# Low-rank products with 128 stationary columns, and new order tables, in a hybrid attention and RWKV-7 layer

## The diff under test

The four halves' products become products with 128 stationary columns: eight matmuls for a tile in place of sixteen, the same operands and the same banks. The order tables of TensorE, VectorE, ScalarE and GpSimd are replaced; the sets of steps are the same. In `PE_TILE`, `b0` and `b1` go ahead of `a0` and `a1`. The pattern of every engine is shown in full, the heads and tails are left out here (they are reordered in the same manner; the head of TensorE moves `rx` 0, `lb` 0 and `lakv` 0 forward).

```diff
 PE_TILE = [
-    ("a3", 0), ("b3", 0), ("tr_1", 0), ("as0", 0), ("b4", 0), ("a4", 0), ("tr_v", 1), ("a5", 0),
-    ("lb", 1), ("u0", 0), ("ln", 1), ("lora", 2), ("bu0", 0), ("a0", 1), ("b0", 1), ("ssq", 2), ("as1", 0), ("a1", 1),
- ("b1", 1), ("u1", 0), ("rx", 2), ("b2", 1), ("a2", 1), ("lakv", 1), ("bu1", 0),
-    ("tr_0", 1),
+    ("a3", 0), ("b3", 0), ("tr_1", 0), ("as0", 0), ("b4", 0), ("a4", 0), ("tr_v", 1), ("a5", 0), ("lb", 1),
+    ("u0", 0), ("ln", 1), ("lora", 2), ("bu0", 0), ("b0", 1), ("a0", 1), ("ssq", 2), ("as1", 0), ("b1", 1),
+    ("a1", 1), ("u1", 0), ("rx", 2), ("b2", 1), ("a2", 1), ("lakv", 1), ("bu1", 0), ("tr_0", 1),
 ]
 DVE_TILE = [
-    ("kt", 1), ("E0", 1), ("G0", 1), ("xw0", 2), ("st0", 0), ("ET0", 1), ("ssm", 2), ("aa0", 2), ("xw2", 2),
-    ("cs", 2), ("ET1", 1), ("dm", 2), ("t2", 2), ("kk", 2), ("ET2", 1), ("k2", 2), ("st1", 0), ("ET3", 1), ("ET4", 1),
-    ("at", 2),
+    ("ET3", 0), ("at", 1), ("ET4", 0), ("kt", 1), ("E0", 1), ("G0", 1), ("xw0", 2), ("aa0", 2), ("st0", 0),
+    ("ET0", 1), ("ssm", 2), ("xw2", 2), ("cs", 2), ("ET1", 1), ("dm", 2), ("t2", 2), ("kk", 2), ("k2", 2),
+    ("ET2", 1), ("st1", 0),
 ]
 ACT_TILE = [
-    ("Vtok", 2), ("pe", 2), ("R0", 1), ("TT", 1), ("ksq", 3), ("U0", 1), ("xw1", 3), ("LX0", 2), ("R1", 1),
-    ("aa1", 3), ("rw", 3), ("LX1", 2), ("U1", 1), ("e2", 3), ("pm", 3), ("LX2", 2), ("tw", 4), ("kb0", 2),
-    ("LX3", 2), ("kb1", 2), ("dpe", 3), ("LX4", 2),
+    ("pm", 2), ("LX4", 1), ("TT", 1), ("Vtok", 2), ("U0", 1), ("ksq", 3), ("xw1", 3), ("aa1", 3), ("LX0", 2),
+    ("R1", 1), ("rw", 3), ("LX1", 2), ("U1", 1), ("e2", 3), ("LX2", 2), ("kb0", 2), ("pe", 3), ("LX3", 2),
+    ("dpe", 3), ("R0", 2), ("tw", 4), ("kb1", 2),
 ]
 POOL_TILE = [
-    ("pcb", 1), ("kka", 1), ("bt", 1), ("kx", 2), ("Sd0", 0), ("rn", 2), ("aa2", 2), ("Sd1", 0), ("pca", 1),
-    ("dp", 2),
+    ("bt", 1), ("kx", 2), ("pca", 0), ("pcb", 1), ("Sd0", 0), ("Sd1", 0), ("rn", 2), ("aa2", 2), ("dp", 2),
+    ("kka", 2),
 ]
@@ lora(t)
                 for a in range(PAIRS):
-                    for half in range(2):
-                        c = slice(a * P + half * CHUNK, a * P + (half + 1) * CHUNK)
-                        ow = product(bank("lora_w")[rows(half), tile(a)], w2a2_s[0:64, c], tw[0:64, :])
-                        oa = product(bank(name)[rows(half), tile(a)], w2a2_s[64:P, c], zT[64:P, RWA, tile(t)])
+                    c = slice(a * P, (a + 1) * P)
+                    ow = product(bank("lora_w")[:, c], w2a2_s[0:64, c], tw[0:64, :])
+                    oa = product(bank(name)[:, c], w2a2_s[64:P, c], zT[64:P, RWA, tile(t)])
                 ow.then_inc(filled("lora_w"), 1)
                 oa.then_inc(filled(name), 1)
```

More of the change, by code:

```diff
@@ L79 @@
     ("proj", 9), ("proj", 10), ("lora", 0), ("proj", 11), ("ssq", 0), ("proj", 12), ("proj", 13), ("tr_v", 0),
-    ("proj", 14), ("proj", 15), ("rx", 0), ("proj", 16), ("proj", 17), ("proj", 18), ("ln", 0), ("lb", 0),
-    ("lora", 1), ("proj", 19), ("a0", 0), ("b0", 0), ("ssq", 1), ("a1", 0), ("b1", 0), ("tr_0", 0), ("lakv", 0),
-    ("a2", 0), ("b2", 0), ("rx", 1),
+    ("proj", 14), ("rx", 0), ("proj", 15), ("proj", 16), ("proj", 17), ("proj", 18), ("lb", 0), ("ln", 0),
+    ("lora", 1), ("proj", 19), ("a0", 0), ("b0", 0), ("ssq", 1), ("lakv", 0), ("a1", 0), ("b1", 0),
+    ("tr_0", 0), ("a2", 0), ("b2", 0), ("rx", 1),
 ]
 PE_TILE = [
[4 rows of a table removed]
[3 rows of a table added]
 ]
@@ L155 @@
 POOL_TAIL = [
-    ("pcb", 7), ("kka", 7), ("bt", 7), ("pca", 7), ("rt", 7), ("rk", 7), ("Sd0", 6), ("Sd1", 6), ("gg", 7),
+    ("bt", 7), ("pca", 6), ("pcb", 7), ("pca", 7), ("gg", 7), ("rt", 7), ("Sd0", 6), ("rk", 7), ("Sd1", 6),
     ("Sd0", 7), ("bv", 7), ("var", 7),
```

## The computation

```python
h = rms_norm(x, attn_norm_g[l])
z = h @ w_in[l]                                  # 1024 x 2560
zs = zr + (zr_prev - zr) * rwkv_mu[l]            # token shift
# the two low-rank products, each 64 -> 512
w_log = -softplus(-(w0 + tanh(xw) @ w2)) - 0.5   # decay
a = sigmoid(a0 + xa @ a2)                        # in-context rate
kk = xk * k_k                                    # then normalised for each head
k = xk * (1.0 + (a - 1.0) * k_a)
y = rwkv7_recurrence(r, exp(-exp(w_log)), k, v, -kk, kk * a)
# ... group norm, bonus, gate; x += concat([attn, y]) @ w_out; MLP; last norm
```

## Where the time went without the edit

| | before |
|---|---|
| median of three runs | 447.42 us |
| the profiled execution's own time | 448.91 us |
| its span on the slowest core | 447.2 us |
| spans of the eight cores | 443.6 to 447.2 us |
| PE busy | 414.5 us (93%), 6554 records |
| DVE / ACT / POOL busy | 316.4 / 246.1 / 166.0 us |
| chain that ended last | PE 55%, issue 27%, ACT 6%, DVE 5%, POOL 4% |

### Profiler output for the unedited kernel

The page is one execution under the profiler, slowest core; times in us unless marked ns, Lnnn a source line. Parts: engine busy times, 40 slices in busy tenths (PEclk is TensorE's granted clock), DMA queues, the critical chain, the costliest instruction groups (busy, mean ns, idle before and its releaser), DMA issues.

```text
span 447.2 us, 15135 instructions; the slowest of 8 cores (443.6 to 447.2 us)
## 1 busy us (share of the span) xinstructions
PE 414.5 (93%) x6554; PEld 356.1 (80%) x6554; DVE 316.4 (71%) x501; ACT 246.1 (55%) x410; POOL 166.0 (37%) x182
## 2 busy tenths in 40 slices
PE   6999999999999989988888898899998999999993
PEld 5787888888999878877778787777887788888882
DVE  1873945544698587685857576785489899999993
ACT  4951000000536166756566675657735888787871
POOL 3737886322377384644636262730210000000000
PEclk9799999999999999999999999999999999999998
DMA  7999112111051001222222221223146999999911
GB/s 219 326 268 278 40 47 53 57 44 53 35 122 18 3 3 46 58 51 51 52 51 52 50 69 47 61 51 74 50 142 170 292 327 341 336 320 321 335 53 47
DMA packets 17842, 56.06 MB, mean 125 GB/s; under 512 B 3952, under 2 KB 3952, under 8 KB 17776
## 3 DMA queue, kind: packets, MB, share of 16 engines
q1 hardware_dynamic: 17776, 55.09, 41.1%
HBM read 54.56 MB, written 0.52 MB: 123 GB/s over the span
## 4 chain that ended last, share of the span: by engine, by line
PE 55%; issue 27%; ACT 6%; DVE 5%; POOL 4%; DMA 1%; POOLq 0%; SPq 0%; ACTq 0%; DVEq 0%
PE bank L1633 16%; PE bank L1580 16%; PE bank L1557 6%; PE chain L1585 4%; PE bank L1552 3%; POOL rn L1041 2%; PE chain L1892 2%; ACT GX L656 2%; ACT VU L656 2%; PE chain L1866 1%; DVE w_lo L1244 1%; PE chain L1876 1%; PE chain L1580 1%; POOL wu_lo L957 1%; DMA w_raw<-in_w_units 1%
## 5 line engine op out<-in xcount | busy, mean ns | idle before, releaser
L1244 DVE TENSOR_TENSOR w_lo<-w_raw,w_hi 128x1024 fp32r<-128x1024 f32 x72 | 85.4, 1222 | 4.2 <-ACT w_hi L656 1.6
L656 ACT ACTIVATE w_hi<-w_raw 128x1024 fp32r<-128x1024 f32 x72 | 75.4, 1063 | 15.4 <-PE bank L1952 9.0
L656 ACT ACTIVATE wu_hi<-w_raw 128x1024 fp32r<-128x1024 f32 x20 | 20.9, 1055 | 80.6 <-PE bank L1580 58.9
L957 POOL TENSOR_TENSOR wu_lo<-w_raw,wu_hi 128x512 fp32r<-128x512 f32 (+1 forms) x20 | 43.2, 2163 | 57.1 <-ACT wu_hi L656 57.0
L656 ACT ACTIVATE GX<-bank 128x512 f32<-128x512 f32 (+1 forms) x80 | 39.9, 551 | 19.3 <-PE bank L1633 19.1
L1244 DVE TENSOR_TENSOR ET<-bank,level 128x256 f32<-128x256 f32 x80 | 30.0, 416 | 26.2 <-PE bank L1633 26.2
L1020 POOL TENSOR_TENSOR ss<-ss,neg_half 128x1 f32<-128x1 f32 (+1 forms) x3 | 2.8, 926 | 110.5 <-DVE ss L1535 92.1
L1633 PE MATMUL bank<-GX,ET 64*64 64x128 f32 (+1 forms) x1024 | 33.4, 260 | 3.7 <-DVE ET L1244 2.0
L1633 PE MATMUL bank<-ET,GX 64*64 64x64 f32 x1280 | 32.0, 220 | 3.0 <-ACT GX L656 2.0
L1198 DVE TENSOR_TENSOR z_tmp<-bank,rs1b 128x512 f32<-128x512 f32 x17 | 11.0, 687 | 31.5 <-PE bank L1580 31.5
L1633 PEld LDWEIGHTS bank<-ET,GX 64*64 64x64 f32 x1280 | 28.3, 134 | 6.2 <-ACT GX L656 4.3
(11 more groups left out here) (252 smaller groups left out, 1050.9 us busy)
## 6 DMA issues: line engine op xcount, KB each, us to landing
w_raw<-in_w_rest SPq DMA_DIRECT2D x56, 512.0 KB, 8.9
w_raw<-in_w_units SPq DMA_DIRECT2D x20, 512.0 KB, 10.2
w_raw<-in_w_rest SPq DMA_DIRECT2D x128, 64.0 KB, 2.3
xs<-in_x_t SPq DMA_DIRECT2D x8, 512.0 KB, 11.1
x<-in_x_own SPq DMA_DIRECT2D x1, 512.0 KB, 4.9
gf_s<-in_g_final SPq DMA_DIRECT2D x1, 512.0 KB, 6.7
out<-y_out SPq DMA_DIRECT2D x2, 256.0 KB, 2.2
w2a_s<-in_w2a SPq DMA_DIRECT2D x1, 256.0 KB, 14.9
```

Of the source, the lines that this page charges most:

```text
L656: return nc.scalar.activation(o, i, f, **kw)
L957: G.tensor_tensor(flat(wu_lo[n % UNIT_RING][:])[:, c], w_raw[n % RAW][:, c], flat(wu_hi[n % UNIT_RING][:])[:, c].bitcast(F32), ALU.subtrac ...
L1244: return V.tensor_tensor(o, a, b, op)
```

## On the chip

The kernel now needs 0.66% less time.

| | before | after |
|---|---|---|
| median of the timed runs | 447.42 us | 444.47 us |
| ratio, with its 95% interval | | 0.9934 (0.991 to 0.9959) |
| the profiled execution's own time | 448.91 us | 444.35 us |
| its span on the slowest core | 447.2 us | 442.5 us |
| spans of the eight cores | 443.6 to 447.2 us | 437.8 to 442.5 us |

The change takes 0.4 to 0.9% off: a small gain, clear of noise and well within 2%. In some executions, most of the last four experiments' among them, TensorE's clock fell on some cores; none of these enters a ratio, of those four experiments only stretches are compared and not whole times, and of the kernel before 20 executions are free of it.

A forecast was written before the change was run, and what follows sets the result against it. TensorE was taken to set the pace, busy 18.20 to 19.05 us of a 20.80 us middle tile. The sum was 447.4 - 0.4 (low-rank products) - 2 (order tables) = 445.0 us, range 440.5 to 450.5.

The forecast's parts named there:

- The low-rank products take as long as before, and at most 0.1 us a tile is saved in loads and issue: Low-rank step on TensorE: still eight groups, 0.88 us a tile; term put at 0, at most 0.1 us saved.
- The order tables save 1 to 3 us, through GpSimd's S_dec and pc moved ahead of rn, and nothing is lost in the head: Eight tiles: kka up to 1.3 us earlier, 0.1 to 0.4 us a tile saved; about nothing net in head and tail.
- What is left for the tables is the idle time of TensorE: Middle tile of 20.80 us: TensorE idles about 2 to 2.5 us, which the order tables could save.
- The way to slower, that products with 128 columns run one after the other: Low-rank step: 16 x 0.11 instead of 8 x 0.11 us, 0.88 us more a tile, about 454.5 us, still within 2%.

The follow-up runs named there:

- the last four experiments: Wide-products kernel plus eight tiny products, 32 start products (five tiles 98.2 us), or 32 waits; kernel before plus 32 start products (five tiles 99.4 us).
- two halves of this set: In the kernel before, TensorE's new table alone: 452.05 us, ratio 1.0105; the new tables of VectorE, ScalarE and GpSimd alone: 451.98 us, ratio 1.0108.

## Afterwards

### Why the number was right and the reason was not

The prediction said 445.0 us, faster by about 2.4 us, and 444.47 us was measured, faster by 2.95 us. Of its steps, one held as far as it went and the main one fell: the number came out by luck, as a gain that was put at almost nothing took the place of one that did not exist.

- *The low-rank products take as long as before, and at most 0.1 us a tile is saved in loads and issue.* The first half held: groups of records still start every 0.11 us, and the step takes 1.09 us against 1.03. The second half is the term that was mis-sized; the prediction put it at 0 and then took 0.4 us for it in its sum. With the wide products alone, all tables kept, the kernel took 443.01 us against 446.58 us (ratio 0.991, 0.9892 to 0.9927), 3.6 us instead of 0.4 us. **The main cause of the gain is the wide products, through the supply of TensorE's instructions: its stream is 32 instructions shorter in each tile and the ends of its blocks fall elsewhere, and its "issue" stops (idle time with no semaphore to wait for) fell from 5.2 to 1.7 us in the five middle tiles, third to eighth low-rank step (means over the cores), and these tiles from 101.9 to 97.3 us.** None of this lies in the step that was edited.
- *The order tables save 1 to 3 us, through GpSimd's S_dec and pc moved ahead of rn, and nothing is lost in the head.* This step failed. The new tables alone took 448.37 us, 0.34% more than before (0.16 to 0.52%). The move itself happened, and the product of aa and kk came forward by 0.9 us (it starts 4.6 us after rn instead of 5.5 us, where up to 1.3 us was forecast). But the step behind it, GpSimd's keys_b, started later after rn, 10.69 us instead of 8.98 us, since it now waits 4.37 us for ScalarE's exponential. The waits for rn_wide and TT did shrink, from 3.1 to 0.5 us on one core, and were replaced by other waits and by "issue". Before the middle tiles, from the first to the second low-rank step, the tables lose 1.4 us, 1.3 us of it a longer wait of the projection for VectorE.
- *What is left for the tables is the idle time of TensorE.* Half of that idle time was "issue", 6.5 us of 12.5 us of waits in the stretch read on one core (means over the cores in the five tiles: 5.2 of 10.7 us), and nothing in it waits for another engine's table: the new tables alone left it at 5.1 us. The prediction read 4.0 us of it and passed over it; "issue" in the middle of a run of equal products was the sign.
- *The way to slower, that products with 128 columns run one after the other:* it did not happen. The two halves of the rows still run side by side. (The stated range ended at 450.5 us, short of the 454.5 us that this way would have given.)

The changed kernel thus holds a gain from the products and a small loss from the tables: 0.9934 together, 0.991 with the products alone. The two intervals overlap, but the loss is also seen on its own, as said above.

What the stops are is shown by their place. Counted over all of TensorE's instructions, all 87 stops of the kernel before (five tiles, eight cores) and all 29 with the wide products alone stand at position 187 to 189 modulo 256, and they move along when 128 instructions are put ahead of them. Each ends 1.2 to 1.7 us after the end of a transfer of instructions. The page of the profile has 52 such transfers with 0.85 MB, 16 KB each, and 51 after 256 instructions were taken out. The Trainium skill, page "Runtime: NRT & Kernel Launch", section "Instruction fetch mechanics", says that instructions are refilled in blocks of 256 and that the crossing is mostly hidden. The first agrees with the trace, by those positions and the one transfer less. The second does not hold in these tiles, where the stops took 5.2 us of 102; here the measurement decides.

A tile has 1295 instructions of TensorE with the narrow products and 1263 with the wide ones, the separate waits included. That is 15 more and 17 fewer than five blocks, so from tile to tile the boundary comes earlier in the one and later in the other.

How much of it is the number of instructions and how much their place was not told apart. The stream was moved once, by 128 instructions at the start:

| | as they stand | 128 places further on |
|---|---|---|
| narrow products, five tiles | 101.9 us | 99.4 us |
| wide products, five tiles | 97.3 us | 98.2 us |
| narrow products, second low-rank step to output projection | 176.7 us | 175.7 us |
| wide products, second low-rank step to output projection | 172.3 us | 174.4 us |

At the same number, the shift changed the five tiles by -2.5 us with the narrow products and by +0.9 us with the wide ones, and the longer stretch by -1.0 and +2.1 us. At the shifted place the wide products are worth 1.2 us (longer stretch 1.3 us), at the place of the kernel before 4.6 us (4.4 us). Each figure is from one profile, that of the kernel before is long as a whole (its execution took 448.91 us where the medians are 447.42 and 446.58 us), and the five tiles differ by 3 to 5 us between the cores of the shifted kernels. So a part of the gain may be luck of place, and none of the four differences by a shift is sure in size. An estimate for the number: at the 101.9 us that five tiles of 1295 instructions took, 32 instructions are 0.5 us a tile, 2.5 us in five tiles, if the supply of instructions sets the pace throughout. That it nearly did before is seen at the boundaries: TensorE passed 189 of 200 within 1.7 us of the end of a transfer, with the wide products 136 of 200. Two tries to put the number of instructions back without moving anything else, with eight products of two columns a tile and with empty waits, took 1.4 and 2.6 us a low-rank step by themselves and decided nothing.

Also open is where the 0.34% of the new tables go beyond the 1.4 us: the other stretches of one profile show no loss, but they are compared with the long profile of the kernel before.

### What to carry to other kernels

When an engine is over 90% busy with thousands of short instructions, read the "issue" share inside its steps: where such stops come at a fixed distance in the stream, the supply of instructions is late, and fewer instructions can then help even if the step with fewer of them gets no shorter. Before reading stretches of one profile to 1 or 2 us, look where its own time lies among the other executions. Test the parts of a joint change one by one before believing any of them; here the part that looked free made the gain, and the part that looked like the gain cost a little. Order tables for several engines are one object: two halves of this set cost 1% each.

### What the runs showed of the hardware that was not expected

- TensorE stopped for 0.2 to 1.3 us in the middle of runs of equal products, with no semaphore to wait for, always at the same position modulo 256 of its instructions (187 to 189, 87 stops before and 29 with the wide products), and 1.2 to 1.7 us after a 16 KB transfer of instructions had ended.
- TensorE used up a block of 256 instructions in 4.0 us in these tiles (101.9 us for 5 x 1295), where one transfer took 0.9 to 1.6 us.
- Two streams of 64 rows by 128 columns, and four of 64 by 64, both start a group every 0.11 us for 128 fp32 columns.
- An instruction of TensorE that only waits on a semaphore that had long passed took about 0.08 us between products (3.57 to 3.83 us instead of 1.09 us with 32 more, at full clock).
- A product of two columns that alternates with wide ones in the same rows cost 0.17 us (1.39 us for eight).
